# A hybrid block on 8 cores: keys' weights and keys' products moved ahead of the first layer's last chunk

## The chip, the cores and the metric

One Trainium2 chip, all 8 cores, each with its own program instance and no exchange between them. The metric is the time of one execution in microseconds of the slowest core; lower is better.

## What is computed

One block for 512 tokens of 1024 features, in float32. Cut to what matters:

```python
mod = silu(c) @ w_ada + b_ada;  shift, scale, gate = split(mod, 3)
h = rms_norm(x, norm_g) * (1 + scale) + shift
proj = h @ w_in        # x_lru z_lru q k_cmp v_cmp k_slc v_slc k_win v_win gates z_nsa
h_lru = rg_lru(causal_depthwise_conv(x_lru, conv_w, conv_b), ...)  # two 64x64 block products, tanh/exp, a scan over tokens
y_lru = rms_norm(h_lru, g_out_lru) * silu(z_lru)
kc, vc = compress_blocks(k_cmp), compress_blocks(v_cmp)  # two-layer gelu over blocks of 32 tokens
o = g0 * attention(q, kc, vc) + g1 * attention(q, ks, vs) + g2 * attention(q, kw, vw)   # with ALiBi slopes
y_nsa = rms_norm(o, g_out_nsa) * silu(z_nsa)
out = x + gate * (concat([y_lru, y_nsa]) @ w_out)
```

## The kernel before, in words

Each core computes the output of its own 64 tokens; what all tokens need (the LRU's input, the keys and values) every core computes for all 512, in an order of tokens in which its own come last. Nothing but program order on each of the five engines and semaphores orders the work; the order is written out by hand.

**Begin.** SP issues the transfers in one queue: c, small columns, x (four tiles of 128 tokens), then per chunk k of 128 input features (KC = 8) the two parts of the modulation's weights `ada_w` (a ring of 4) and the first layer's weights `a_raw` (a ring of 4, L239 and L242), then `kv_raw` (the keys' and values' weights, two halves of 1 MB, L247), `q_w` (L249), the gate blocks' weights, `w2`, and so on. VectorE normalises x; TensorE transposes it (`turn_x`, L961) into banks B_T = (6, 7, 4, 5); chunks 4 to 7 are transposed late (`turn_late`, within chunks 1, 2, 4 and 5) into banks 6 and 7.

**First layer.** Per chunk k VectorE reduces two modulation products (`modulate`, L656, 128x1024 each), ScalarE writes h in a rounded part `h_hi` (L384) and in full `h_f` (`h_parts`), VectorE the difference `h_lo` (L678); the weights are split likewise into `a_hi` (ScalarE L374, chunks 0 and 7 on VectorE) and `a_lo` (L673). TensorE multiplies 18 times 512 columns per chunk (`product`, L981): six of a_hi and h_hi, six of a_lo and h_hi, six of a_hi and h_lo, into six banks (0 to 3 the LRU's input x_lru, 4 and 5 the input of the compression).

**Keys and values.** Per tile of 128 tokens t, `kv_high(t)` is two products per chunk (h_lo and h_hi with `kv_hi`, L1027 and L1028, 16 in all) and `kv_low(t)` one (L1035, 8 in all). Tile t goes to bank B_KV[t] = (6, 7, 0, 1). ScalarE writes `kv_hi` in four pieces (`kv_half`, L407), VectorE `kv_lo` (L728).

**LRU.** ScalarE copies x_lru from its banks (`lru_out`, L411) and starts the convolution with its newest tap (`newest_tap`, L415); VectorE adds three taps for two tiles of channels at a time (`conv`, L744). Then per tile of channels ct: `gates_of(ct)` on TensorE (8 products of 64x512, L1049), `rg_act(ct)` on ScalarE (three tanh, L442 and L445), `input_gate(ct)` on VectorE (L772), `decay(ct)` on ScalarE (L450, L451, L453). `gates_of(ct)` waits for the convolution (`conv_tap`), and for ct above 0 for `rg_tanh`, that is for rg_act(ct - 1), which reads the same two banks. ScalarE's order is tile_out(0), tile_out(1), rg_act(0), decay(0), rg_act(1), tile_out(2), rg_act(2), decay(1), rg_act(3), tile_out(3), decay(2), the squares of the queries (L468), decay(3). TensorE's order is

```python
        kv_high(0, 0, 4); kv_high(1, 0, 4); kv_high(0, 4, KC); kv_high(1, 4, KC)
        kv_low(0); kv_low(1)
        gates_of(0); kv_high(2); gates_of(1); kv_low(2); kv_high(3, 0, 3)
        gates_of(2); kv_high(3, 3, KC); gates_of(3); kv_low(3)
        q_project(); z_project(0); hidden(0)
```

(here several to a line). `q_project` is L1058. Then come the flips of keys and queries, the scores of eight units with their bias, exponential, transposes and products with the values, with the compression's second layer among them.

**Tail.** The compressed attention's scores `c_s` get their bias and maximum on VectorE (to L908), four exponentials on ScalarE (L546), a normalisation on VectorE (L919) and transposes (L1245); ScalarE copies these to `c_pt` (L553), TensorE multiplies them with vc (L1250). In the same stretch ScalarE writes six scaled identities (`diagonals`, L538) with which TensorE sums the output gate, and squares the LRU's output (`y_sq`, L549); small activations on `root` load a table of functions ahead of their use (L543, L547).

Of the kernel before, what the change touches and what calls it, by code (L numbers as in the profile page):

```python
# [60 lines left out]
def build_program(nc):  # L61
# [57 lines left out]
    sq_out = [sb(f"sq_out{t}", [P, D], r_kv + 4096 * t) for t in range(T)]  # L119
    x_t = sb("x_t", [P, 2, S], r_kv + 20480)  # L120
    kv_raw = [sb(f"kv_raw{n}", [P, 4, 512], r_kv + 8192 * n) for n in range(2)]
# [107 lines left out]
    def sync_program(sp):  # L229
# [4 lines left out]
        for k in range(KC):  # L234

            if k >= ADA_SLOTS:
                sp.wait_ge(mod_step, 2 * (k - ADA_SLOTS + 1))
            for part in (1, 0):
                sp.dma_start(ada_w[k % ADA_SLOTS][:, part], ada[k, part]).then_inc(ada_in[k % ADA_SLOTS][part], 16)  # L239
            if k >= A_RAW:  # L240
                sp.wait_ge(a_lo_ready, k - A_RAW + 1)
            sp.dma_start(a_raw[k % A_RAW][:], w_a[k]).then_inc(a_in[k % A_RAW], 16)  # L242

        sp.wait_ge(x_ss, T)
        sp.wait_ge(c_mm, 1)
        for n in range(2):
            sp.dma_start(kv_raw[n][:].rearrange("p k n -> p (k n)"), w_kv[n]).then_inc(kv_in[n], 16)  # L247
        for n in range(2):
# [89 lines left out]
    def act_program(act):  # L338
# [37 lines left out]
        def h_parts(k):  # L376

            act.wait_ge(turned, k + 1)
            act.wait_ge(s1_ready, k + 1)
            act.wait_ge(mod_step, 2 * k + 2)  # L380
            if k in (2, 3):
                act.wait_ge(x_t_ready, k - 1)
            src = x_t[:, k - 2] if k in (2, 3) else bank(B_T[k % 2])
            sc.activation(h_hi[:, k, :], src, ACT.Identity, bias=mod[:, k, 0:1], scale=s1[:, k:k + 1]).then_inc(h_hi_ready, 1)  # L384
            if k >= H_RING:
                act.wait_ge(h_lo_ready, k - H_RING + 1)
            sc.activation(h_f[k % H_RING][:], src, ACT.Identity, bias=mod[:, k, 0:1], scale=s1[:, k:k + 1]).then_inc(h_ready, 1)
            if k == 0:
                for j in range(2):
                    act.wait_ge(turned, 3 + j)  # L390
                    sc.activation(x_t[:, j], bank(B_T[2 + j]), ACT.Copy).then_inc(x_t_ready, 1)
            act.wait_ge(h_ready, k + 1)
            sc.activation(h_own[:, k, :], h_f[k % H_RING][:, S0:S], ACT.Copy).then_inc(own_ready, 1)
# [4 lines left out]
        h_parts(0)  # L398
        for k in range(1, KC):
            if k < KC - 1:  # L400
                a_high(k)
            h_parts(k)

        def kv_half(n):
# [12 lines left out]

        kv_half(0)
        lru_out(0)
        lru_out(1)  # L420
        kv_half(1)
        newest_tap(0)
# [93 lines left out]
        pt_copy(2)  # L516
        pt_copy(3)
        act.wait_ge(zt_mm, 1)
        sc.activation(z_t[:], bank(B_Z).rearrange("p (z n) -> p z n", z=2), ACT.Tanh, scale=0.5).then_inc(z_tanh, 1)
        act.wait_ge(ht_mm, 1)  # L520
        sc.activation(gl_g[:], bank(B_CB)[:, 0:HID].rearrange("p (m n) -> p m n", m=2), ACT.Copy).then_inc(gt_ready, 1)
        prob(6)
# [19 lines left out]
        diagonals(0)  # L542
        sc.activation(root[:, 3:4], eps[:], ACT.Exp)  # L543
        act.wait_ge(cs_sub, 1)
        for a in range(PAIRS):
            sc.activation(c_s[:, a, :], c_s[:, a, :], ACT.Exp, scale=0.25 ** a, bias=c_max[:, a:a + 1], accum_out=c_den[:, a:a + 1]).then_inc(cs_exp, 1)  # L546
        sc.activation(root[:, 7:8], eps[:], ACT.Sqrt)  # L547
        act.wait_ge(lru_h_ready, CT)
        sc.activation(y_sq[:, 0, :].rearrange("p (c n) -> p c n", c=CT), lru_h[:, :, S0:S], ACT.Square).then_inc(l_sq, 1)  # L549
        diagonals(1)  # L550
        diagonals(2)
        act.wait_ge(ct_mm, 1)
        sc.activation(c_pt[:].rearrange("p k n -> p (k n)"), ps[0:CW, B_CB, :], ACT.Copy).then_inc(cpt_ready, 1)  # L553
        act.wait_ge(l_ss, 1)
        sc.activation(root[:, 0:1], bank(B_SS)[:, 0:1], ACT.Sqrt, scale=1.0 / LRU, bias=eps[:, 0:1]).then_inc(root_l, 1)
# [8 lines left out]
    def dve_program(dve):  # L564
# [100 lines left out]
        def a_low(k):  # L665
# [7 lines left out]
            v.tensor_tensor(a_lo[k % A_HL][:], a_raw[k % A_RAW][:], a_hi[k % A_HL][:].bitcast(F32), ALU.subtract).then_inc(a_lo_ready, 1)  # L673

        def h_low(k):
            dve.wait_ge(h_hi_ready, k + 1)
            dve.wait_ge(h_ready, k + 1)
            v.tensor_tensor(h_lo[:, k, :], h_f[k % H_RING][:], h_hi[:, k, :].bitcast(F32), ALU.subtract).then_inc(h_lo_ready, 1)  # L678
# [28 lines left out]
        for k in range(KC):  # L707
            if k == KC - 1:
                a_high(k)
            a_low(k)  # L710
            if 1 <= k < KC - 1:
                modulate(k + 1, 1)
            h_low(k)
            if k == 0:
                modulate(1, 1)
            if k + 1 < KC:
                scale_column(k + 1)
                modulate(k + 1, 0)
            if k == 0:

                dve.wait_ge(c_tanh, 1)
                link(v.scalar_tensor_tensor(out=c_silu[:], in0=c_t[:], scalar=1.0, in1=c_col, op0=ALU.add, op1=ALU.mult))
                v.tensor_scalar(c_silu[:], c_silu[:], 0.5, None, ALU.mult).then_inc(c_ready, 1)
        link(v.memset(lru_x[:, :, 0:3], 0.0))

        def kv_low_part(n):
            dve.wait_ge(kv_hi_ready, 2 * n + 2)
            v.tensor_tensor(kv_lo[n][:], kv_raw[n][:], kv_hi[n][:].bitcast(F32), ALU.subtract).then_inc(kv_lo_ready, 1)  # L728

# [16 lines left out]

        kv_low_part(0)
        clear_edges(0)
        kv_low_part(1)
        conv(0)  # L750
# [199 lines left out]
    def pe_program(pe):  # L950
# [20 lines left out]
        pe.wait_ge(ident_ready, 1)  # L971
        pe.wait_ge(cb_step, 2)
        for t in range(T):
            pe.wait_ge(x_ready, t + 1)
            for k in range(4):
                last = turn_x(k, t)
                if t == T - 1:
                    last.then_inc(turned, 1)
        def product(k, m, w, h, start=False, stop=False):
            dst = bank(B_X[m] if m < CT else B_CMP[m - CT])  # L980
            return mm(dst, w[k % A_HL][:, m * P:(m + 1) * P], h[:, k, :], start=start, stop=stop)  # L981
# [15 lines left out]

        for k in range(KC):

# [16 lines left out]
            for m in range(WM):  # L1016
                last = product(k, m, a_hi, h_lo, stop=(k == KC - 1))
                if k == KC - 1 and m < CT:
                    last.then_inc(xl_done, 1)
            last.then_inc(a_done, 1)  # L1020

        def kv_high(t, k0=0, k1=KC):
# [51 lines left out]
        def hidden(half):  # L1074
# [9 lines left out]
            return last  # L1084

        kv_high(0, 0, 4)
        kv_high(1, 0, 4)
        kv_high(0, 4, KC)
        kv_high(1, 4, KC)
        kv_low(0)  # L1090
        kv_low(1)
        gates_of(0)
        kv_high(2)
        gates_of(1)
        kv_low(2)
        kv_high(3, 0, 3)
# [255 lines left out]
```

## Time and profile before

| what | us |
|---|---|
| median of 3 runs | 133.87 (133.53 to 134.05) |
| the profiled execution | 133.68 |
| its span, core 7, the slowest | 131.9 |
| spans of all cores | 129.8 to 131.9 |
| TensorE busy with products, core 7 | 116.1 (88%) |
| VectorE busy | 109.7 (83%) |
| ScalarE busy | 89.7 (68%) |
| mean rate of the transfers | 273 GB/s |

Times in the rows below are counted from the span's start. A product of 512 columns is shown with a length of 0.39 us, which is its place in a pipeline; how far two stand apart is what they cost. Where a row ends in brackets, it is the time that the engine was idle before it and what ended that.

### The profile page before, as it was taken

Reading aid. Unit: us, or ns where it says so; the run is one execution under the profiler, and the core shown is the slowest. Engines: PE = TensorE matmul, PEld = TensorE weight load, DVE = VectorE, ACT = ScalarE, POOL = GpSimd, SP = SyncE. Lnnn points to the kernel's source line nnn. Section 1 sums busy time; section 2 is a strip of 40 time slices with the busy share of each in tenths; the row PEclk is TensorE's granted clock in tenths of the full one; section 3 lists DMA queues with packets and bytes.
Section 4 is the critical chain, followed back from the end, with each engine's and each line's share of the span. In section 5 each row is a group of like instructions: output and inputs, shape, how many; then the busy total and the mean of one; then the engine's idle time right before and its main releaser. Section 6 shows DMA issues by size and latency. Waiting matters only on the chain.

```text
span 131.9 us, 2043 instructions; the slowest of 8 cores (129.8 to 131.9 us)
## 1 busy us (share of the span) xinstructions
PE 116.1 (88%) x698; PEld 80.3 (61%) x698; DVE 109.7 (83%) x261; ACT 89.7 (68%) x170; POOL 15.0 (11%) x27
## 2 busy tenths in 40 slices
PE   2800869999999999999999999999999998999680
PEld 1201557888888888888855764666655676753440
DVE  4968789999888993849997998359989999998491
ACT  4099795567427738499267869999634999979400
POOL 6600000000000005800000000003950000000000
PEclk9999999999999999999999999999999999999999
DMA  1999999999999999999999988019999999992002
GB/s 29 231 267 318 334 351 328 324 333 344 320 343 331 353 325 321 327 318 319 383 338 318 350 276 333 7 30 328 286 293 325 316 340 330 284 407 94 0 0 80
DMA packets 7707, 36.06 MB, mean 273 GB/s; under 512 B 1041, under 2 KB 1425, under 8 KB 5394
## 3 DMA queue, kind: packets, MB, share of 16 engines
q1 hardware_dynamic: 7538, 35.81, 83.0%
q10 hardware_dynamic: 160, 0.13, 0.3%
q8 instruction: 5, 0.08, 0.2%
q14 instruction: 4, 0.03, 0.1%
HBM read 35.68 MB, written 0.26 MB: 273 GB/s over the span
## 4 chain that ended last, share of the span: by engine, by line
PE 67%; DVE 12%; DMA 8%; ACT 5%; issue 2%; SPq 2%; DVEq 0%
PE ps L981 27%; DMA ada_w<-ada 8%; PE ps L1027 6%; PE ps L1035 6%; PE ps L1028 6%; PE ps L1069 5%; PE ps L1082 5%; PE ps L1049 3%; PE ps L1058 3%; PE ps L1127 2%; SPq L233 2%; DVE sc_sb L845 1%; PE ps L961 1%; DVE sc_sb L853 1%; PE ps L1139 1%
## 5 line engine op out<-in xcount | busy, mean ns | idle before, releaser
L981 PE MATMUL ps<-h_hl,a_hi 128*128 128x512 f32 x96 | 25.1, 406 | 0.8 <-ACT h_hl L384 0.8
L981 PEld LDWEIGHTS ps<-h_hl,a_hi 128*128 128x128 f32 x96 | 18.7, 196 | 5.2 <-ACT h_hl L384 1.2
L656 DVE CUSTOM_DVE_ANT_0 ada_w<-ada_w,c_b,cols_sb 128x1024 f32<-128x1024 f32 x16 | 20.5, 1282 | 1.4 <-DMA ada_w<-ada 1.3
L981 PE MATMUL ps<-h_hl,a_lo 128*128 128x512 f32 x48 | 14.0, 423 | 0.0
L961 PE MATMUL ps<-ident,xt 128*128 128x128 f32 x32 | 6.6, 351 | 7.5 <-DVE xt L648 6.8
L1027 PE MATMUL ps<-kv_hi,h_hl 128*128 128x512 f32 x32 | 12.7, 397 | 0.0
L1028 PE MATMUL ps<-kv_hi,h_hl 128*128 128x512 f32 x32 | 12.5, 390 | 0.0
L961 PEld LDWEIGHTS ps<-ident,xt 128*128 128x128 f32 x32 | 4.9, 179 | 10.5 <-issue 8.3
L374 ACT ACTIVATE a_hi<-a_raw 128x768 fp32r<-128x768 f32 x6 | 5.1, 848 | 8.9 <-DMA a_raw<-w_a 8.9
L981 PEld LDWEIGHTS ps<-h_hl,a_lo 128*128 128x128 f32 x48 | 9.6, 206 | 2.0
L673 DVE TENSOR_TENSOR a_lo<-a_raw,a_hi 128x768 fp32r<-128x768 f32 x8 | 7.7, 958 | 1.1 <-ACT a_hi L374 0.9
L744 DVE SCALAR_TENSOR_TENSOR lru_h<-lru_x,cols_sb,lru_h 128x512 f32<-128x512 f32 x12 | 8.1, 747 | 0.0
L728 DVE TENSOR_TENSOR kv_lo<-kv_raw,kv_hi 128x2048 fp32r<-128x2048 f32 x2 | 5.0, 2500 | 3.8 <-ACT kv_hi L407 3.8
L325 POOL TENSOR_SCALAR bias<-bias 64x512 f32<-64x512 f32 x2 | 3.0, 1488 | 45.1 <-DVE h_hl L678 45.1
L1035 PE MATMUL ps<-kv_lo,h_hl 128*128 128x512 f32 x32 | 8.0, 397 | 0.0
L1027 PEld LDWEIGHTS ps<-kv_hi,h_hl 128*128 128x128 f32 x32 | 6.0, 188 | 2.9 <-issue 1.6
L492 ACT ACTIVATE sc_sb<-sc_sb,negmax 128x512 f32<-128x512 f32 x8 | 5.7, 720 | 2.8 <-DVE negmax L845 2.8
L1035 PEld LDWEIGHTS ps<-kv_lo,h_hl 128*128 128x128 f32 x32 | 5.9, 188 | 2.8 <-issue 1.6
L1183 PE MATMUL ps<-out_w,y 128*64 128x256 f32 (+1 forms) x48 | 7.4, 453 | 0.0
L778 DVE CUSTOM_DVE_ANT_0 gate_r<-gate_r,c_b 128x1024 f32<-128x1024 f32 x6 | 7.3, 1220 | 0.0
L1082 PE MATMUL ps<-w,cmp_x 128*62 128x256 f32 x64 | 7.3, 381 | 0.0
L384 ACT ACTIVATE h_hl<-ps,mod,s 128x512 fp32r<-128x512 f32 x6 | 4.6, 774 | 3.5 <-DVE mod L656 3.5
(219 smaller groups left out, 243.2 us busy)
## 6 DMA issues: line engine op xcount, KB each, us to landing
ada_w<-ada SPq DMA_DIRECT2D x16, 512.0 KB, 14.6
w<-w SPq DMA_DIRECT2D x2, 2048.0 KB, 31.2
out_w<-w_o SPq DMA_DIRECT2D x4, 1024.0 KB, 20.4
a_raw<-w_a SPq DMA_DIRECT2D x8, 384.0 KB, 15.7
gate_r<-gate_rows SPq DMA_DIRECT2D x3, 1024.0 KB, 16.7
q_w<-w_q SPq DMA_DIRECT2D x2, 1072.0 KB, 24.5
xt<-x_rows SPq DMA_DIRECT2D x4, 512.0 KB, 7.4
kv_raw<-w_kv SPq DMA_DIRECT2D x2, 1024.0 KB, 19.6
```

The costliest lines, as they stand in the source:

```text
L656: v.tensor_tensor_reduce(out=r[:, part], in0=r[:, part], in1=c_b[:], scale=0.5, scalar=b_col[:, part, k:k + 1], op0=ALU.mult, op1=ALU.add, ...
L673: v.tensor_tensor(a_lo[k % A_HL][:], a_raw[k % A_RAW][:], a_hi[k % A_HL][:].bitcast(F32), ALU.subtract).then_inc(a_lo_ready, 1)
L744: v.scalar_tensor_tensor(out=lru_h[:, ct, :], in0=lru_x[:, ct, i:i + S], scalar=cols_a[:, ct, R_CW + i:R_CW + i + 1], in1=lru_h[:, ct, :], ...
L778: v.tensor_tensor_reduce(out=gate_r[n][:, j], in0=gate_r[n][:, j], in1=c_b[:], scale=0.5, scalar=0.0, op0=ALU.mult, op1=ALU.add, accum_out ...
L961: return flip(bank(B_T[k if k < 4 else k % 2])[:, t * P:(t + 1) * P], xt[:, t, k * P:(k + 1) * P], ident[:])
L981: return mm(dst, w[k % A_HL][:, m * P:(m + 1) * P], h[:, k, :], start=start, stop=stop)
L1027: mm(dst, h_lo[:, k, tok], kv_hi[k // 4][:, k % 4, :], start=(k == 0), stop=False)
L1028: mm(dst, h_hi[:, k, tok], kv_hi[k // 4][:, k % 4, :], start=False, stop=False)
L1035: last = mm(dst, h_hi[:, k, tok], kv_lo[k // 4][:, k % 4, :], start=False, stop=(k == KC - 1))
L1069: last = mm(ps[e * HD:e * HD + HD, B_Z, 0:256], h_own[:, k, :], (zn_w, zl_w)[n][k // 4][:, k % 4, e * 256:(e + 1) * 256], start=(k == 0), ...
L1082: last = mm(ps[w * HD:w * HD + 2 * NCMP, B_HID, 0:HID], cmp_x[w][:, var, j8, KV * var:KV * (var + NCMP)], w1[w][:, j, :], start=(j == 0), ...
L1183: last = mm(ps[e * OWN:(e + 1) * OWN, dst, 0:count], y[:, c0 + ct, :], out_w[(c0 + ct) // 2][:, (c0 + ct) % 2, e * 512 + first:e * 512 + f ...
```

## The change

- SP issues the two transfers of `kv_raw` ahead of the transfers of chunk 7 (k = 7) of `ada_w` and `a_raw`, no longer behind them.
- TensorE multiplies chunks 0 to 6, then waits for `h_ready` 7 and `x_t_ready` 3, multiplies chunks 0 to 6 of the keys of tiles 0 and 1, then chunk 7 of the first layer, then chunk 7 of the keys. The keys' bank 7 held the transposed x of chunk 7; ScalarE copies that to a buffer `x_t7` first.
- `kv_high(2)` stands ahead of `gates_of(0)`, behind a wait for `cb_ready` 1, and `kv_low(2)` between `gates_of(0)` and `gates_of(1)`.
- ScalarE writes both halves of `kv_hi` ahead of chunk 7's h. VectorE writes `kv_lo` of the first half, then does chunk 7's modulation.
- TensorE transposes the identity 12 times ahead of the transposes of x, and 4 times behind them.
- ScalarE copies `gl_g` ahead of the tanh of `z_t`; two diagonals go ahead of the exponentials of c_s, `y_sq` ahead of the load of the root's table, `c_pt` ahead of the last two diagonals.

```diff
@@ sync_program
         for k in range(KC):
+            if k == KC - 1:
+                sp.wait_ge(x_ss, T)
+                sp.wait_ge(c_mm, 1)
+                for n in range(2):
+                    sp.dma_start(kv_raw[n][:].rearrange("p k n -> p (k n)"), w_kv[n]).then_inc(kv_in[n], 16)
             if k >= ADA_SLOTS:
                 sp.wait_ge(mod_step, 2 * (k - ADA_SLOTS + 1))
...
-        sp.wait_ge(x_ss, T)
-        sp.wait_ge(c_mm, 1)
-        for n in range(2):
-            sp.dma_start(kv_raw[n][:].rearrange("p k n -> p (k n)"), w_kv[n]).then_inc(kv_in[n], 16)
@@ act_program
-        for k in range(1, KC):
-            if k < KC - 1:
-                a_high(k)
+        for k in range(1, KC - 1):
+            a_high(k)
             h_parts(k)
+        act.wait_ge(turned, KC)
+        sc.activation(x_t7[:], bank(B_T[1]), ACT.Copy).then_inc(x_t_ready, 1)
...
         kv_half(0)
+        kv_half(1)
+        h_parts(KC - 1)
         lru_out(0)
         lru_out(1)
-        kv_half(1)
...
+        act.wait_ge(ht_mm, 1)
+        sc.activation(gl_g[:], bank(B_CB)[:, 0:HID].rearrange("p (m n) -> p m n", m=2), ACT.Copy).then_inc(gt_ready, 1)
         act.wait_ge(zt_mm, 1)
         sc.activation(z_t[:], bank(B_Z).rearrange("p (z n) -> p z n", z=2), ACT.Tanh, scale=0.5).then_inc(z_tanh, 1)
-        act.wait_ge(ht_mm, 1)
-        sc.activation(gl_g[:], bank(B_CB)[:, 0:HID].rearrange("p (m n) -> p m n", m=2), ACT.Copy).then_inc(gt_ready, 1)
...
         sc.activation(root[:, 3:4], eps[:], ACT.Exp)
+        diagonals(1)
         act.wait_ge(cs_sub, 1)
         for a in range(PAIRS):
             sc.activation(c_s[:, a, :], c_s[:, a, :], ACT.Exp, scale=0.25 ** a, bias=c_max[:, a:a + 1], accum_out=c_den[:, a:a + 1]).then_inc(cs_exp, 1)
-        sc.activation(root[:, 7:8], eps[:], ACT.Sqrt)
         act.wait_ge(lru_h_ready, CT)
         sc.activation(y_sq[:, 0, :].rearrange("p (c n) -> p c n", c=CT), lru_h[:, :, S0:S], ACT.Square).then_inc(l_sq, 1)
-        diagonals(1)
-        diagonals(2)
+        sc.activation(root[:, 7:8], eps[:], ACT.Sqrt)
         act.wait_ge(ct_mm, 1)
         sc.activation(c_pt[:].rearrange("p k n -> p (k n)"), ps[0:CW, B_CB, :], ACT.Copy).then_inc(cpt_ready, 1)
+        diagonals(2)
@@ dve_program
-            if 1 <= k < KC - 1:
+            if 1 <= k < KC - 2:
                 modulate(k + 1, 1)
             h_low(k)
+            if k == KC - 2:
+                kv_low_part(0)
+                modulate(k + 1, 1)
...
-        kv_low_part(0)
+        kv_low_part(1)
         clear_edges(0)
-        kv_low_part(1)
         conv(0)
@@ pe_program
         pe.wait_ge(cb_step, 2)
+        for n in range(12):
+            flip(bank(B_X[0])[:, 0:P], ident[:], ident[:])
         for t in range(T):
...
+        for n in range(4):
+            flip(bank(B_X[0])[:, 0:P], ident[:], ident[:])
...
+        pe.wait_ge(h_ready, KC - 1)
+        pe.wait_ge(x_t_ready, 3)
         kv_high(0, 0, 4)
         kv_high(1, 0, 4)
-        kv_high(0, 4, KC)
-        kv_high(1, 4, KC)
+        kv_high(0, 4, KC - 1)
+        kv_high(1, 4, KC - 1)
+        chunk(KC - 1)
+        kv_high(0, KC - 1, KC)
+        kv_high(1, KC - 1, KC)
         kv_low(0)
         kv_low(1)
+        pe.wait_ge(cb_ready, 1)
+        kv_high(2)
         gates_of(0)
-        kv_high(2)
+        kv_low(2)
         gates_of(1)
-        kv_low(2)
         kv_high(3, 0, 3)
```

## Rows read from the trace of the kernel before

**Rows 1.** Cores: span and mean granted clock of TensorE.

```profile
core 1: 131.7 us, clock 0.985
core 7: 131.9 us, clock 1.000
```

**Rows 2.** Chain that ended last, core 7: start us, length us, engine and line.

```profile
18.60 8.00 PE ps L981 x24
26.59 0.44 PE ps L961 x4
...
44.82 10.91 PE ps L981 x48
...
66.61 1.02 PE ps L1049 x8
...
82.52 3.77 PE ps L1058 x32
```

**Rows 3.** Timeline of TensorE, core 7: start, length, operation, idle before.

```profile
12.87 1.94 PE L961 MATMUL ps<-ident,xt 128*128 128x128 f32 x8 [6.76 <-DVE xt L648]
...
18.60 2.07 PE L981 MATMUL ps<-h_hl,a_hi 128*128 128x512 f32 x4 [0.78 <-ACT h_hl L384]
```

**Rows 4.** Timeline of TensorE, core 1, begin to the keys' first product.

```profile
17.82 1.19 PE L981 MATMUL ps<-h_hl,a_hi 128*128 128x512 f32 x4 [1.11 <-ACT h_hl L384]
...
22.78 1.66 PE L981 MATMUL ps<-h_hl,a_hi 128*128 128x512 f32 x6 [0.59 <-ACT h_hl L384]
...
41.65 1.66 PE L981 MATMUL ps<-h_hl,a_hi 128*128 128x512 f32 x6 [0.68 <-ACT h_hl L384]
...
54.49 0.39 PE L1027 MATMUL ps<-kv_hi,h_hl 128*128 128x512 f32 x1
```

**Rows 5.** Timeline of ScalarE, core 7, h of chunks 1 and 5.

```profile
22.73 0.78 ACT L384 ACTIVATE h_hl<-ps,mod,s 128x512 fp32r<-128x512 f32 x1 [0.57 <-DVE mod L656]
...
39.63 0.85 ACT L374 ACTIVATE a_hi<-a_raw 128x768 fp32r<-128x768 f32 x1 [2.52 <-DMA a_raw<-w_a]
40.38 0.77 ACT L384 ACTIVATE h_hl<-ps,mod,s 128x512 fp32r<-128x512 f32 x1
```

**Rows 6.** Issues at 30 to 33.8 us, core 7: KB each, us to landing.

```profile
a_raw<-w_a SPq DMA_DIRECT2D x1, 384.0 KB, 15.6
...
kv_raw<-w_kv SPq DMA_DIRECT2D x1, 1024.0 KB, 18.1
...
kv_raw<-w_kv SPq DMA_DIRECT2D x1, 1024.0 KB, 21.0
```

**Rows 7.** Timeline of core 7, 68 to 80 us: the chain between gate products.

```profile
68.47 1.40 ACT L445 ACTIVATE lru_d<-ps,hb 64x512 f32<-64x512 f32 x2
...
69.90 0.69 DVE L772 SCALAR_TENSOR_TENSOR lru_h<-lru_d,lru_h 128x512 f32<-128x512 f32 x1 [0.84 <-ACT lru_d L445]
...
73.42 1.40 ACT L445 ACTIVATE lru_d<-ps,hb 64x512 f32<-64x512 f32 x2
...
77.02 0.69 ACT L442 ACTIVATE lru_c<-ps,hb 128x512 f32<-128x512 f32 x1 [1.52 <-PE ps L1049]
...
79.39 0.21 PEld L1049 LDWEIGHTS ps<-lru_h,bd 64*64 64x64 f32 x8 [0.37 <-ACT lru_d L445]
```

**Rows 8.** Timeline of core 7, 118 to 124 us: the tail.

```profile
118.29 0.32 ACT L546 ACTIVATE c_s<-c_s,c_max 128x32 f32<-128x32 f32 x1 [0.67 <-DVE c_max L908]
...
119.65 1.28 ACT L547 ACT_TABLE_LOAD   x1
...
120.90 0.61 PE L1245 MATMUL ps<-ident,c_s 128*32 128x128 f32 x4
...
121.36 1.27 ACT L538 ACTIVATE gate_diag<-ident,g_col 128x128 f32<-128x128 f32 x4
...
122.54 0.57 ACT L553 ACTIVATE c_pt<-ps 32x512 f32<-32x512 f32 x1
...
123.16 0.65 PE L1250 MATMUL ps<-c_pt,vc 32*64 32x256 f32 x4 [1.06 <-ACT c_pt L553]
```

More of the change, by code:

```diff
@@ L119, in build_program @@
     sq_out = [sb(f"sq_out{t}", [P, D], r_kv + 4096 * t) for t in range(T)]
-    x_t = sb("x_t", [P, 2, S], r_kv + 20480)
+    x_t, x_t7 = sb("x_t", [P, 2, S], r_kv + 20480), sb("x_t7", [P, S], r_lru + 8256)
     kv_raw = [sb(f"kv_raw{n}", [P, 4, 512], r_kv + 8192 * n) for n in range(2)]
@@ L380, in h_parts @@
             act.wait_ge(mod_step, 2 * k + 2)
-            if k in (2, 3):
-                act.wait_ge(x_t_ready, k - 1)
-            src = x_t[:, k - 2] if k in (2, 3) else bank(B_T[k % 2])
+            if k in (2, 3, KC - 1):
+                act.wait_ge(x_t_ready, min(k - 1, 3))
+            src = x_t[:, k - 2] if k in (2, 3) else x_t7[:] if k == KC - 1 else bank(B_T[k % 2])
             sc.activation(h_hi[:, k, :], src, ACT.Identity, bias=mod[:, k, 0:1], scale=s1[:, k:k + 1]).then_inc(h_hi_ready, 1)
@@ L673, in a_low, with kv_low_part @@
             v.tensor_tensor(a_lo[k % A_HL][:], a_raw[k % A_RAW][:], a_hi[k % A_HL][:].bitcast(F32), ALU.subtract).then_inc(a_lo_ready, 1)
+        def kv_low_part(n):
+            dve.wait_ge(kv_hi_ready, 2 * n + 2)
+            v.tensor_tensor(kv_lo[n][:], kv_raw[n][:], kv_hi[n][:].bitcast(F32), ALU.subtract).then_inc(kv_lo_ready, 1)
         def h_low(k):
@@ L724, in dve_program @@
         link(v.memset(lru_x[:, :, 0:3], 0.0))
-        def kv_low_part(n):
-            dve.wait_ge(kv_hi_ready, 2 * n + 2)
-            v.tensor_tensor(kv_lo[n][:], kv_raw[n][:], kv_hi[n][:].bitcast(F32), ALU.subtract).then_inc(kv_lo_ready, 1)
         def clear_edges(ct0):
@@ L996, in first_chunk, with chunk @@
                 product(0, m, a_lo, h_hi)
-        for k in range(KC):
+        def chunk(k):
             if k == 0:
@@ L1020, in pe_program @@
             last.then_inc(a_done, 1)
+        for k in range(KC - 1):
+            chunk(k)
         def kv_high(t, k0=0, k1=KC):
```

## The prediction

> **What bounds the kernel now.** I read the spans of the cores first: core 7 is the slowest at 131.9 us, core 1 only 0.2 us behind at a mean granted clock of 0.985 [rows 1]. The profiled execution took 133.68 us, so 1.8 us lie outside the span; the median of the three runs, 133.87, is 0.2 above it. Next the chain of work that ended last, in order of time: from 18.60 us to 106 it stays on TensorE. The last 48 products of the first layer take 10.91 us, 0.227 each, and the gate products at 66.61 and the queries' product at 82.52 stand in the same unbroken chain [rows 2]. So moving TensorE's products in this stretch gains nothing; a faster clock, less work or a new wait counts. From 118.29 the chain runs over ScalarE's exponentials and copies, and TensorE waits for the last of these [rows 8].
>
> **Clock at the begin.** On core 7 the first 24 products take 8.00 us [rows 2]; at 0.227 they would be 5.45, so 2.55 us are lost. The first four, 2.07 us with 0.39 of pipeline tail, stand 0.43 apart [rows 3], which is 512 columns at 1.2 GHz; later ones stand 0.227 apart, which is 2.4 GHz. Core 1 is a natural experiment: its first four take 1.19 us, so it was at the high level almost from its first product, after transposes of x alone. But it then waits 0.59 us for h of chunk 1 and 0.68 for h of chunk 5, and starts the keys' products at 54.49 [rows 4], 1.1 to 1.2 us ahead of core 7 (18.60 + its 144 products and 16 transposes: 55.7), of which 0.8 is its earlier first product (17.82 against 18.60). Behind chunk 5 stands a transfer: ScalarE of core 7 too sits 2.52 us until a_raw of chunk 5 lands [rows 5].
>
> So I bound the gain of the fillers by when h arrives. At the high level a chunk takes 18 x 0.227 = 4.09 us, and 0.44 more where four late transposes stand in it [rows 2]. Core 7: h of chunk 1 is written at 22.73 + 0.78 = 23.51 [rows 5]; with 0.17 to TensorE, and 6 x 4.09 + 4 x 0.44 = 26.3 for chunks 1 to 6, chunk 6 ends at 50.0 to 50.1 (a few hundredths more per chunk in practice). It now ends a chunk before 55.7, at 51.5 to 51.6. By h of chunk 5 (40.38 + 0.77 = 41.15 [rows 5]) it would be 41.15 + 0.17 + 2 x 4.09 + 0.44 = 49.9, no tighter. Core 7 gains **1.4 us**, not 2.55. On core 1 h of chunk 5 is the last wait already, so it gains **0**. Eight cold transposes take 1.94 us, 0.22 apart, behind a wait of 6.76 us [rows 3]; twelve fillers are 2.6 us and lie in the last part of that wait, and the four behind the last turn (0.9 us) lie mostly in the wait before the first product, 0.78 us [rows 3]. Cost 0 to 0.1, taken as 0.
>
> The Trainium skill speaks against this part: "TensorE: Matmul & The Clock Gate", Part 4 (PE-mode transpose), says that transposes don't count as busy for the clock in the same way. By that rule the fillers gain nothing. Core 1, at the high level after transposes alone, disagrees [rows 4].
>
> **Keys' weights ahead of chunk 7's.** The two transfers of kv_raw take 18.1 and 21.0 us to land, the a_raw of chunk 7 issued just before them 15.6 [rows 6]: the queue is full and needs about 3.2 us for 1 MB. On SP the two issues move from behind ada and w_a of chunk 7 to ahead of them. Landing now: a_raw 7 at 47.6, kv at 50.7 and 54.2. After: kv at 46.2 and 49.5, ada 7 at 51.1 and 52.7, a_raw 7 at 54. The last byte lands at the same time, so SP's later queue is untouched, except the second w1, whose issue waits for chunk 7's modulation: it is issued 6 us later, behind a queue that is full then too, and is used after 89. Chunk 7's inputs on VectorE and ScalarE: two modulations of 1.28 end at 54.1, h at 55.0, a_hi at 54.8, a_lo at 55.8, h_lo at 56.5. TensorE is free at 50.1, does 28 products of the keys (28 x 0.227 = 6.35) and wants chunk 7's h at 56.5 and h_lo at 59.2. That is hidden with 1.5 us to spare; on a core with later transfers, like core 1, with half of it. Without that cover it costs 0.5. I take 0, as the copy x_t7 on ScalarE falls into its wait for that modulation. Both kernels have the same products, so this part gains nothing by itself.
>
> **The order behind chunk 7.** This decides. Now the 16 products of kv_high(2) lie between gates_of(0) and gates_of(1), eight of kv_low(2) and six of kv_high(3) between 1 and 2. After the change kv_high(2) stands ahead of gates_of(0): behind chunk 7 come 4 products of the keys and 16 of kv_low (4.54 us), while the convolution's fifth tap is done 1.7 + 5 x 0.68 = 5.1 us behind chunk 7; with kv_high(2) gates_of(0) comes at 8.2. That spares a wait of 0.6. But gates_of(ct) waits for rg_tanh of ct - 1, a chain over ScalarE and VectorE. Let g be the start of gates_of(0), now 66.61. Rows 7 give: three tanh until g + 3.26 (68.47 + 1.40); VectorE's product until g + 3.98 (69.90 + 0.69); decay(0) until g + 6.1; three tanh of tile 1 until g + 8.21 (73.42 + 1.40); then 0.25 to TensorE (79.14 to 79.39 at gates_of(3), the one place where it waits for them today, 0.37 [rows 7]). So gates_of(1) can't start before g + 3.5, nor gates_of(2) before g + 8.46.
>
> TensorE after the change: gates_of(0) 1.02 [rows 2], eight products 1.82 + 0.2 for the switch, ready at g + 3.06, a stall of **0.45**; gates_of(1) 1.02 and six products 1.37, ready at g + 5.9, a stall of **2.56**. From g + 8.46: 1.02, ten products 2.5, gates_of(3) at g + 12.0 (its tanh are done at 11.74: no stall) 1.02, kv_low(3) 2.04, the queries' product 3.77 [rows 2]: done at g + 18.85. Today it ends at 82.52 + 3.77 = 86.29 = g + 19.68, with kv_high(2) in it; ahead of g that costs 16 x 0.227 = 3.63. The end moves by 18.85 + 3.63 - 19.68 = **2.8 us**. ScalarE confirms it: today it waits 1.52 us at 77.02 [rows 7]; then it would be busy from g + 1.1 to g + 18.9, where it squares the queries. Nobody absorbs it: the keys' scales, the flips and the scores all start from that product. Lower bound 1.5 (half of the stall hidden by something I don't see), upper 3.5.
>
> **The tail.** Today the exponentials are followed by a table load, 119.65 to 120.93, y_sq, four diagonals, 121.36 to 122.63, and c_pt, for which TensorE waits 1.06 us; c_pt's input L1245 is done at 121.51 [rows 8]. After: two diagonals go ahead of the exponentials, into a wait of 0.67 us (0.7 long: cost 0 to 0.05), y_sq precedes the load, and c_pt starts at 119.65 + 0.30 + 1.28 + 0.20 = 121.45, with L1245 at 121.5 instead of 122.55. The other two diagonals end with c_pt's product, at 122.7. Gain **1.0 us**, bounds 0.8 and 1.1. gl_g ahead of z_t frees a little of TensorE's time, off the chain: 0.
>
> **Sum.** Core 7: 131.9 - 1.4 + 2.8 - 1.0 = 132.3. Core 1: 131.7 - 0 + 2.8 - 1.0 = 133.5. Which core has the late transfers varies, and core 1's lowered clock [rows 1] may not recur; I put the slowest core between, at 133.1. With 1.8 outside the span and 0.2 to the median: **135.1 us**, own range 134.3 to 135.7.
>
> **Rivals.**
> A. The fillers don't lift the clock. For it: core 7 ran sixteen transposes and stayed low until 23.4. Core 7: 131.9 + 2.8 - 1.0 = 133.7, so 135.7. Chance 0.17.
> B. Faster: the whole 2.55 us of lost clock is banked, since h comes as early as TensorE asks. 131.9 - 2.55 + 2.8 - 1.0 = 131.15, so 133.1; it decides from a clock gain of 1.8 us on every core. Against it: core 1's two waits [rows 4]. Chance 0.10.
> C. The stall at gates_of(2) is only half of 2.56: 133.8. Against it the rows of ScalarE themselves. Chance 0.15.
> D. A stall of 2.6 us drops the clock, and the next ten products run at the low level, 10 x 0.2 = 2 us more: 137.1. No stretch of the trace has such a wait amid products. Chance 0.08.
> The forecast has 0.50.
>
> **Numbers.** 0.5% is about what a measurement can tell from no change: 133.2 to 134.5. Slower by more: nearly all of the forecast, A and D, 0.67. Within: C, the forecast's low end and a part of B, 0.25. Faster: 0.08. Range 133.4 to 136.4, leaving out D and most of B.
>
> **What the new profile would show.** First products 0.227 apart on all cores, followed by waits for h; keys' products from about 50.2 and no wait at chunk 7; ahead of the third set of gate products a wait of 2 to 2.6 us for ScalarE's tanh, ahead of the second 0.4; c_pt right behind a table load, and nearly no wait for it. I am wrong if TensorE doesn't wait at the gates, if chunk 7 waits for transfers, or if the start of the keys' products, less the products moved ahead, moves by more than 1.5 us.

## The result and the profile after

The changed kernel is slower: the median is 136.94 us over four executions, 133.7 for the kernel before in the same measurement, ratio 1.0194 [1.014, 1.0249]. The ratio leaves out one disturbed execution of 152.27 us, in which cores 4 and 5 had a mean granted clock of 0.83, and the same disturbance shapes the times of e5 to e8 below (medians 151.2, 148.9, 150.15 and 148.6 for 138.2 of the kernel before), so that of these four only cores at full clock are read. The other three executions took 135.9, 136.33 and 137.55. The profiled one is that of 135.9, with a span of 134.0 us (1.9 outside it). Forecast were 135.1 with a range of 133.4 to 136.4, and 137.1 for rival D: the middle of the three undisturbed executions lies at the upper edge of the range, and the median of all four above it.

The page of the kernel after: the span, TensorE's busy time, its granted clock in 40 slices, and two groups of products (busy, mean ns of one, idle before them and what ended it).

```profile
span 134.0 us, 2079 instructions; the slowest of 8 cores (131.0 to 134.0 us)
PE 118.3 (88%) x714; PEld 81.9 (61%) x714; DVE 109.7 (82%) x261; ACT 90.0 (67%) x171; POOL 16.5 (12%) x27
PEclk9999999999999999999999968999999999999997
L979 PE MATMUL ps<-ident 128*128 128x128 f32 x12 | 2.8, 423 | 5.1 <-DVE c_b L692 5.1
L1061 PE MATMUL ps<-lru_h,bd 64*64 64x512 f32 x32 | 5.0, 706 | 2.5 <-ACT lru_d L448 2.5
```

The gate products (L1061) now have 2.5 us of idle time ahead of them, all ended by ScalarE's tanh, and the row of the granted clock (PEclk, in tenths) has a dip of two slices, 77 to 84 us. The row of L979 is the fillers. The cores, as in [rows 1]:

```profile
core 0: 134.0 us, clock 0.982
core 1: 131.6 us, clock 1.000
core 4: 132.3 us, clock 0.996
core 6: 133.6 us, clock 0.974
```

TensorE's timeline of core 0, the slowest (L990 the first layer, L1039, L1040 and L1047 the keys, L1061 the gates, L1070 the queries, L1268 the product of `c_pt`):

```profile
17.69 0.60 PE L987 MATMUL ps<-ident 128*128 128x128 f32 x4
19.09 1.21 PE L990 MATMUL ps<-h_hl,a_hi 128*128 128x512 f32 x4 [0.80 <-ACT h_hl L385]
...
24.05 1.66 PE L990 MATMUL ps<-h_hl,a_hi 128*128 128x512 f32 x6 [0.54 <-ACT h_hl L385]
...
56.75 0.39 PE L1040 MATMUL ps<-kv_hi,h_hl 128*128 128x512 f32 x1
56.98 1.52 PE L990 MATMUL ps<-h_hl,a_hi 128*128 128x512 f32 x6
...
69.31 1.09 PE L1061 MATMUL ps<-lru_h,bd 64*64 64x512 f32 x8
70.33 2.11 PE L1047 MATMUL ps<-kv_lo,h_hl 128*128 128x512 f32 x8
72.68 1.09 PE L1061 MATMUL ps<-lru_h,bd 64*64 64x512 f32 x8 [0.24 <-ACT lru_d L448]
...
77.62 1.78 PE L1061 MATMUL ps<-lru_h,bd 64*64 64x512 f32 x8 [2.26 <-ACT lru_d L448]
79.33 0.80 PE L1039 MATMUL ps<-kv_hi,h_hl 128*128 128x512 f32 x1
79.92 0.63 PE L1040 MATMUL ps<-kv_hi,h_hl 128*128 128x512 f32 x1
80.35 0.63 PE L1039 MATMUL ps<-kv_hi,h_hl 128*128 128x512 f32 x1
...
81.71 0.40 PE L1039 MATMUL ps<-kv_hi,h_hl 128*128 128x512 f32 x1
...
82.73 1.09 PE L1061 MATMUL ps<-lru_h,bd 64*64 64x512 f32 x8
...
125.31 0.65 PE L1268 MATMUL ps<-c_pt,vc 32*64 32x256 f32 x4
```

Read from the top: behind the fillers the first four products take 1.21 us, the high level, against 2.07 on core 7 before [rows 3], and TensorE then waits 0.54 us for h of chunk 1. Chunk 7 (56.98) follows the last early product of the keys 0.23 us on, so without a wait. The second gate set waits 0.24 us and the third 2.26. Then comes what no core showed in this stretch before: the gate set takes 1.78 us instead of 1.09, and the next keys' products stand 0.43 apart (79.92, 80.35), which is the low level, until about 81.5. The mean granted clock from 76 to 82 us is 0.72 on core 0 and 1.00 on core 4. (At the begin only the distance of the products tells the level: core 7 before has a granted clock of 1.00 from 18 to 22 us, with its products 0.43 apart.) The same stretch of core 4, after the same wait:

```profile
77.49 1.09 PE L1061 MATMUL ps<-lru_h,bd 64*64 64x512 f32 x8 [2.26 <-ACT lru_d L448]
78.51 0.50 PE L1039 MATMUL ps<-kv_hi,h_hl 128*128 128x512 f32 x1
78.85 0.39 PE L1040 MATMUL ps<-kv_hi,h_hl 128*128 128x512 f32 x1
79.08 0.39 PE L1039 MATMUL ps<-kv_hi,h_hl 128*128 128x512 f32 x1
...
84.07 3.83 PE L1070 MATMUL ps<-q_w,h_own 128*64 128x268 f32 x32
```

Core 4 keeps the high level. From the third set to the queries' product it takes 84.07 - 77.49 = 6.58 us, core 0 85.80 - 77.62 = 8.18: the drop costs **1.6 us**. It is there on cores 0, 2 and 6. From the queries' product to the end all eight cores take 48.1 to 48.3 us, so what is lost ahead of it isn't made good.

The chain of work that ended last, core 0, between the second set and the third (start, length, engine and line; L453 and L454 are `decay(0)`, L445 and L448 `rg_act(1)`):

```profile
73.39 0.81 ACT lru_d L453
74.20 0.72 ACT lru_x L454
...
75.48 0.67 ACT lru_c L445
76.17 0.69 ACT lru_d L448
76.89 0.69 ACT lru_d L448
77.62 1.78 PE ps L1061 x8
```

That is the chain of [rows 7], and for its last 2.26 us TensorE has nothing to do beside it.

**Where the 2.1 us between the two slowest cores are** (134.0 against 131.9). Counted to the start of the queries' product, which was at 82.45 us on core 7 before (82.52 in the chain [rows 2]) and is at 85.80 on core 0 now: the begin up to the end of the 144 products and late transposes comes 0.86 earlier (50.63 + 4.08 = 54.71 for 55.57), the stalls add 2.60 and the drop 1.6, together 3.34. From there to the end it is 48.2 us for 49.45: 1.25 less, the tail. 3.34 - 1.25 = 2.1. ScalarE's timeline of core 0 at the tail:

```profile
120.58 0.68 ACT L541 ACTIVATE gate_diag<-ident,g_col 128x128 f32<-128x128 f32 x2
121.63 0.32 ACT L550 ACTIVATE c_s<-c_s,c_max 128x32 f32<-128x32 f32 x1 [0.37 <-DVE c_max L913]
...
122.86 0.40 ACT L552 ACTIVATE y_sq<-lru_h 128x256 f32<-128x256 f32 x1
123.28 1.28 ACT L553 ACT_TABLE_LOAD   x1
...
124.69 0.57 ACT L555 ACTIVATE c_pt<-ps 32x512 f32<-32x512 f32 x1
125.16 0.68 ACT L541 ACTIVATE gate_diag<-ident,g_col 128x128 f32<-128x128 f32 x2
```

From the first exponential to `c_pt` it is 3.06 us, before 122.54 - 118.29 = 4.25 [rows 8], and the wait for `c_pt` ahead of TensorE's product is gone.

### The profile page after: what moved, and what is told of

Its sections match the earlier page's. It is cut to its first block, busy times and chain, and to the rows that moved or that the text cites. A ratio compares the mean times of both kernels' runs of the same rounds, so it can differ in the third digit from the quotient of the medians.

```text
span 133.0 us, 2079 instructions; the slowest of 8 cores (131.0 to 134.0 us)
## 1 busy us (share of the span) xinstructions
PE 117.8 (89%) x714; PEld 82.5 (62%) x714; DVE 109.6 (82%) x261; ACT 89.7 (67%) x171; POOL 15.9 (12%) x27
## 4 chain that ended last, share of the span: by engine, by line
PE 60%; DVE 13%; ACT 9%; DMA 8%; issue 5%; SPq 2%; DVEq 0%; ACTq 0%
PE ps L990 26%; DMA ada_w<-ada 8%; PE ps L1081 5%; PE ps L1094 5%; PE ps L1047 4%; PE ps L1039 4%; PE ps L1040 4%; PE ps L1070 3%; ACT lru_d L448 2%; PE ps L1145 2%; DVE gate_r L783 2%; SPq L233 2%; PE ps L1061 2%; DVE sc_sb L850 1%; PE ps L966 1%
## 5 line engine op out<-in xcount | busy, mean ns | idle before, releaser
L990 PE MATMUL ps<-h_hl,a_hi 128*128 128x512 f32 x96 | 24.8, 402 | 0.8 <-ACT h_hl L385 0.8
L990 PEld LDWEIGHTS ps<-h_hl,a_hi 128*128 128x128 f32 x96 | 18.6, 195 | 5.0 <-ACT h_hl L385 1.0
L990 PE MATMUL ps<-h_hl,a_lo 128*128 128x512 f32 x48 | 13.7, 416 | 0.0
L1039 PE MATMUL ps<-kv_hi,h_hl 128*128 128x512 f32 x32 | 12.7, 396 | 0.0
L1040 PE MATMUL ps<-kv_hi,h_hl 128*128 128x512 f32 x32 | 12.5, 390 | 0.0
L326 POOL TENSOR_SCALAR bias<-bias 64x512 f32<-64x512 f32 x2 | 5.0, 2514 | 51.5 <-DVE h_hl L685 51.4
L990 PEld LDWEIGHTS ps<-h_hl,a_lo 128*128 128x128 f32 x48 | 9.3, 200 | 1.9
L750 DVE SCALAR_TENSOR_TENSOR lru_h<-lru_x,cols_sb,lru_h 128x512 f32<-128x512 f32 x12 | 8.1, 746 | 1.3 <-ACT lru_h L417 1.2
L1047 PE MATMUL ps<-kv_lo,h_hl 128*128 128x512 f32 x32 | 8.0, 397 | 0.0
L1039 PEld LDWEIGHTS ps<-kv_hi,h_hl 128*128 128x128 f32 x32 | 6.0, 188 | 2.8 <-issue 1.6
L1047 PEld LDWEIGHTS ps<-kv_lo,h_hl 128*128 128x128 f32 x32 | 5.8, 188 | 2.8 <-issue 1.6
L966 PE MATMUL ps<-ident,xt 128*128 128x128 f32 x32 | 5.8, 322 | 1.3 <-ACT xt L358 1.3
L1040 PEld LDWEIGHTS ps<-kv_hi,h_hl 128*128 128x128 f32 x32 | 6.0, 188 | 1.2
L979 PE MATMUL ps<-ident 128*128 128x128 f32 x12 | 2.8, 423 | 4.3 <-DVE c_b L692 4.3
L685 DVE TENSOR_TENSOR h_hl<-h_f,h_hl 128x512 fp32r<-128x512 f32 x8 | 5.5, 688 | 1.3 <-ACT h_f L388 1.3
```

The lines of the kernel that those rows point to most:

```text
L750: v.scalar_tensor_tensor(out=lru_h[:, ct, :], in0=lru_x[:, ct, i:i + S], scalar=cols_a[:, ct, R_CW + i:R_CW + i + 1], in1=lru_h[:, ct, :], ...
L966: return flip(bank(B_T[k if k < 4 else k % 2])[:, t * P:(t + 1) * P], xt[:, t, k * P:(k + 1) * P], ident[:])
L1039: mm(dst, h_lo[:, k, tok], kv_hi[k // 4][:, k % 4, :], start=(k == 0), stop=False)
L1040: mm(dst, h_hi[:, k, tok], kv_hi[k // 4][:, k % 4, :], start=False, stop=False)
L1047: last = mm(dst, h_hi[:, k, tok], kv_lo[k // 4][:, k % 4, :], start=False, stop=(k == KC - 1))
```

## Experiments

My theory after the result: two stalls of 2.6 us made by order and late chunk, and on top of them a drop of the clock behind the longer one, which the slowest of eight cores nearly always has. Rivals: the stalls alone (no effect of the clock), and a cost elsewhere, in the begin or the transfers. The first four kernels ran on a chip whose granted clock was about 0.81 for most of the stretch from 30 to 75 us in all four traces: products stood 0.263 us apart there, and the kernel before took 142.44 (25 executions). The second four ran on another chip. The last four ran on a chip where the kernel before took 134.23 (13 executions).

**e1_old_gates: the old order of gates and keys, all else as changed.** Its four lines on TensorE:

```diff
-        kv_high(2)
         gates_of(0)
-        kv_low(2)
+        kv_high(2)
         gates_of(1)
+        kv_low(2)
         kv_high(3, 0, 3)
```

> The changed kernel with one part undone: gates_of(0) stands ahead of kv_high(2) again and kv_low(2) behind gates_of(1), as before the change; chunk 7, transfers, fillers and tail stay as changed. Theory of the order (the prediction's: the order of the gate products makes the stall): the waits ahead of gate products fall from 0.2 + 2.3 us to about 0.8 ahead of the first set and 0 to 0.4 later, the end moves back by 2 us or more, no core loses its clock; 132 to 133 us. Rival, theory of the late chunk (chunk 7 now ends 6.35 us later beside the keys' products, and with it the convolution on VectorE, which must end before its product for the first gates): about 0.8 us of wait ahead of the first set, then 1.5 us ahead of the third whatever the order, the end only 0.4 us earlier if the clock holds; 134.3 to 135.5 us.

Measured 141.36, ratio 0.9927 [0.9894, 0.996]. There is no wait above 0.2 us ahead of any gate set: with products 0.263 apart the second set comes 5.6 us behind the first on five of eight cores (4.89 before at full clock), so TensorE's slower work covers the chain. That settles nothing for the full clock; it was run again (e6).

**e2_keep_clock: 18 transposes of the identity within the long wait**, in a bank that the next product starts afresh.

```diff
         gates_of(1)
+        for n in range(18):
+            flip(bank(B_KV[3])[:, 0:P], ident[:], ident[:])
         kv_high(3, 0, 3)
```

> The changed kernel, and 18 transposes of the identity (0.11 us each at the high level, 2.0 us) between gates_of(1) and kv_high(3, 0, 3), so that TensorE is busy for most of its wait ahead of gates_of(2), which stays as long. Theory of the dropped clock: no core runs the third set of gate products at 1.8 to 2.0 us (three of eight did in the changed kernel), and the slow cores gain 1.6 us: 134.3 to 135.2 us. Rival (the loss of those cores has another cause, or the stall alone makes the whole loss): the third set is slow on some cores as before and the time stays at 136 to 137 us.

143.15, ratio 1.0048 [1.0012, 1.0083]. The transposes fill the wait, and no core drops to the low level behind them; but the changed kernel itself was not run on this chip, so there is nothing to hold that against. Inconclusive, and run again (e9).

**e3_tail_only: the kernel before with ScalarE's tail alone**, and with it `gl_g` ahead of the tanh of `z_t` (not shown here, nor is the unchanged line of `y_sq`).

```diff
+        diagonals(1)
         act.wait_ge(cs_sub, 1)
...
-        sc.activation(root[:, 7:8], eps[:], ACT.Sqrt)
...
-        diagonals(1)
-        diagonals(2)
+        sc.activation(root[:, 7:8], eps[:], ACT.Sqrt)
         act.wait_ge(ct_mm, 1)
...
+        diagonals(2)
```

> The kernel before with the reordering of ScalarE alone: gl_g ahead of z_t, two diagonals ahead of the exponentials, y_sq ahead of the load of the table, c_pt ahead of the last two diagonals. My theory: TensorE's wait for c_pt falls from 1.06 us to near 0 and the whole is 1.0 us faster, 132.7 us. Rival: the wait moves on to the last diagonals or to VectorE's sums, 133.4 or more.

141.49 (four executions, no interval) for 142.44: 0.95 us less, and the wait for `c_pt` is gone from TensorE's waits. That agrees with the term of 1.0, without an interval that would prove it.

**e4_fill_only: the kernel before with the 12 and 4 fillers alone.**

> The kernel before with the sixteen transposes of the identity alone (12 ahead of the transposes of x, 4 behind). My theory: nearly all cores run their first products 0.227 us apart and then wait 0.5 to 1.5 us for h of chunk 1 or later chunks; the keys' products start 0 to 1.4 us earlier by core, the slowest core gains 0.2 to 1.0: 132.9 to 133.5 us. Rival, the whole lost clock is banked: 2 us or more, 131.7 us. Rival, transposes don't lift the clock: no change, 133.7 us.

142.25, ratio 0.9981 [0.9944, 1.0018]: nothing that can be measured. More cores begin at the high level, and they then wait 0.5 to 0.9 us for h.

**e5_after_again: the changed kernel once more.**

> The changed kernel itself, as the reference of the other three on this chip. If the chip grants TensorE the full clock: 2.3 us of wait ahead of the third set of gate products, some cores with that set at 1.8 to 2.0 us, ratio to the kernel before 1.015 to 1.025. If the chip grants about 0.81 from 30 to 75 us (as in runs 1 to 4), the products last longer, so the same chain of ScalarE and VectorE is covered better: wait near 1 us, ratio 1.00 to 1.01.

The mechanism repeats: waits of 0.23 and 2.26 us on every core at full clock. The low level behind the longer one is on cores 0, 2 and 7; there the queries' product starts 8.15 to 8.17 us behind the third set, on the other five 6.57 to 6.61.

**e6_old_gates_again: e1's edit at the full clock.**

> The changed kernel with gates_of(0) ahead of kv_high(2) again and kv_low(2) behind gates_of(1). Theory of the order: no wait above 0.4 us from the second set of gate products on, 2 us or more faster than the changed kernel. Theory of the late chunk: a wait of 0.8 us ahead of the first set and of 1.5 ahead of the third at the full clock, 0.4 us faster where the clock holds, up to 2 us where a core of the changed kernel loses its clock.

Timeline of core 0, TensorE, then VectorE and ScalarE (L750 the convolution of two tiles, L777 `input_gate(0)`, L453 `decay(0)`):

```profile
65.72 1.09 PE L1061 MATMUL ps<-lru_h,bd 64*64 64x512 f32 x8 [0.47 <-DVE lru_h L750]
...
70.58 1.09 PE L1061 MATMUL ps<-lru_h,bd 64*64 64x512 f32 x8
...
76.18 1.09 PE L1061 MATMUL ps<-lru_h,bd 64*64 64x512 f32 x8 [1.09 <-ACT lru_d L448]
...
66.38 4.07 DVE L750 SCALAR_TENSOR_TENSOR lru_h<-lru_x,cols_sb,lru_h 128x512 f32<-128x512 f32 x6
...
71.22 0.69 DVE L777 SCALAR_TENSOR_TENSOR lru_h<-lru_d,lru_h 128x512 f32<-128x512 f32 x1
...
71.94 0.82 ACT L453 ACTIVATE lru_d<-lru_c,n4sp 128x512 f32<-128x512 f32 x1 [2.92 <-DVE lru_h L777]
```

Measured from the end of chunk 6, the queries' product starts 32.62 us on; it was 30.96 before (26.88 + chunk 7's 4.08) and is 33.56 after. So the old order gives back 0.94 of the 2.60 us and 1.66 stay. Here another engine holds: chunk 7 now ends 5.2 us ahead of the first gate set, before it was 11.0, so ScalarE's copies and the convolution begin later. `input_gate(0)` stands behind the second convolution (to 70.4) and comes 5.5 us behind the first gate set, 3.36 before [rows 7]; ScalarE waits 2.92 us for it, and with it the tanh for which the third set waits. The new order hides just this convolution, by `kv_high(2)` ahead of the gates, and pays with the bare chain on ScalarE. In the two orders tried with chunk 7 late, one or the other wait is there.

**e7_decay_late: `decay(0)` behind `rg_act(1)` on ScalarE**, to take 2.1 us out of the chain to the third set.

```diff
         rg_act(0)
-        decay(0)
         rg_act(1)
+        decay(0)
```

> The changed kernel with one move on ScalarE: rg_act(1) ahead of decay(0), nothing else. My theory (TensorE's wait ahead of gates_of(2) is the chain tanh, product on VectorE, decay, tanh): the chain loses the product's 0.75 us and decay's 2.1, rg_act(1) follows gates_of(1) directly and ends at g + 6.7, so the wait falls from 2.3 to 0.8 us and no core loses its clock there; the end is 1.5 us earlier, 3 where the clock was lost. Rival (something else holds gates_of(2), the convolution's taps for instance): the wait stays at 2.3 us.

TensorE of core 0:

```profile
72.82 1.09 PE L1061 MATMUL ps<-lru_h,bd 64*64 64x512 f32 x8 [0.24 <-ACT lru_d L448]
...
76.14 1.09 PE L1061 MATMUL ps<-lru_h,bd 64*64 64x512 f32 x8 [0.64 <-ACT lru_d L448]
...
80.89 1.09 PE L1061 MATMUL ps<-lru_h,bd 64*64 64x512 f32 x8 [1.17 <-ACT lru_d L448]
```

The wait went from 2.26 to 0.64, and 1.17 us of it came back ahead of the fourth set; the queries' product starts 33.17 us behind the keys', only 0.39 earlier. I had expected 1.5. ScalarE has no slack in this stretch: what `decay(0)` no longer delays ahead of `rg_act(1)` it delays ahead of `rg_act(2)`. None of the six cores at full clock in this stretch dropped its level.

**e8_fill_tail: the kernel before with the fillers and the tail.**

> The kernel before with the two parts that I expect to gain: sixteen transposes at the begin and the reordering of ScalarE's tail; the keys' weights and products and the gate products stay as before. My theory: the two gains add, 1.0 us of the tail and 0 to 1.0 of the clock: ratio 0.985 to 0.993, faster than both kernels. Rival: the tail's wait takes in what the begin gains, ratio 0.993 as for the tail alone.

The cores at full clock, 2 and 3, have spans of 129.2 and 128.5, the gates stand as before and without waits. For a ratio it was run again (e11).

**e9_keep_clock_again: e2's edit at the full clock.**

> The changed kernel and 18 transposes of the identity between gates_of(1) and kv_high(3, 0, 3). Read on cores at the full granted clock. So far 6 of 16 such cores of the changed kernel lost the high level at the third set of gate products (1.6 us each), after a wait of 2.3 us. Theory of the dropped clock: with TensorE busy for 2.0 of those 2.3 us no core loses it, the queries' product starts 6.6 us behind the third set on all; about 1.6 us faster than the changed kernel where that had a dropped core: 134.3 to 135.2 us at the full clock. Rival (the level falls for another reason): some cores still start it 8.2 us behind.

TensorE of core 0 (L1115 the transposes):

```profile
73.93 2.19 PE L1115 MATMUL ps<-ident 128*128 128x128 f32 x18
...
77.85 1.09 PE L1061 MATMUL ps<-lru_h,bd 64*64 64x512 f32 x8 [0.33 <-ACT lru_d L448]
78.87 0.50 PE L1039 MATMUL ps<-kv_hi,h_hl 128*128 128x512 f32 x1
79.20 0.39 PE L1040 MATMUL ps<-kv_hi,h_hl 128*128 128x512 f32 x1
```

The third set starts no earlier against the first (8.30 us, after 8.31), so ScalarE's chain is the same and only TensorE's idle time is filled. All eight cores keep the high level. 135.40 (134.69 to 135.88, ten executions), ratio 1.0087 [1.0051, 1.0124]; the changed kernel beside it (e12) 136.59. The two intervals overlap (e12 has 1.008 to 1.0216), so the 1.2 us between the medians would not show the drop's price by themselves; the traces show the drop on five of eight cores of e12 and on none here. What is left is the forecast's 135.1, as a ratio 1.0092.

**e10_move_only: the moved weights, chunk and gates, without fillers and tail.**

> The kernel before with the move alone: keys' weights and 28 keys' products ahead of chunk 7, kv_high(2) ahead of gates_of(0), kv_low(2) behind it; no fillers, the tail as before. My theory: waits of 0.2 and 2.3 us ahead of the second and third set of gate products, nothing gained, so 2.8 us slower than before, 4.4 where the slowest core loses its clock: ratio 1.02 to 1.035. Rival (the move gives back something of its own, as chunk 7's h comes off the path): ratio below 1.015.

138.6, 135.76, 138.53 and 138.6 us for 134.23; four so far apart have no useful interval. Two cores of the profiled execution:

```profile
core 0: 134.0 us, clock 1.000
...
core 4: 136.8 us, clock 0.988
```

Both have the wait of 2.26 us; core 4 has the products 0.43 apart behind it (with cores 1, 2 and 7), core 0 not. In the execution of 135.76 all eight cores have a mean clock of 1.000 and spans of 132.9 to 134.0; in each of the other three, four cores lie at 0.981 to 0.988. So it seems that no core dropped in the one of 135.76, of which no trace was kept. It is 1.5 above the kernel before, less than the 2.6 us of the stalls; over the mean of the eight cores the spans are 2.1 longer (133.5 for 131.3). The rest is open, and so is why the other three are 2.8 us longer when a drop costs 1.6: that the move gives back something of its own isn't excluded.

**e11_fill_tail_again.**

> The kernel before with the sixteen transposes and ScalarE's tail alone. No wait ahead of gate products, as in the kernel before; the tail 1.0 us shorter, the begin 0 to 1.4 by core: ratio 0.985 to 0.993. Rival: only the tail counts on the slowest core, 0.992 to 0.994.

132.09 (132.03 to 132.18), ratio **0.9842 [0.98, 0.9884]**: faster than both kernels. ScalarE and TensorE of core 7 at the tail, where the table load now stands ahead of `c_pt` at once:

```profile
118.43 1.28 ACT L550 ACT_TABLE_LOAD   x1
...
119.83 0.57 ACT L552 ACTIVATE c_pt<-ps 32x512 f32<-32x512 f32 x1
...
120.46 0.65 PE L1254 MATMUL ps<-c_pt,vc 32*64 32x256 f32 x4
```

From the queries' product to the end the tail gives 1.2 us. The rest of the 2.1 between the medians is in the begin or elsewhere: the traces give 0.1 to 0.3 to the keys' first product (mean 54.35 for 54.48, latest 55.24 for 55.57). Some 0.6 to 0.8 is not accounted for, and no trace of the kernel before was kept on this chip.

**e12_after_third: the changed kernel, beside e9 to e11.**

> The changed kernel, as the reference on this chip for the three others. Ratio to before 1.014 to 1.025 at the full clock, with some cores at the low level behind the third set of gate products; at a granted clock of about 0.81 in the stretch from 30 to 75 us 1.00 to 1.01.

136.59 (135.45 to 137.81), ratio 1.0148 [1.008, 1.0216]. Waits as before, five of eight cores drop (0, 1, 2, 3 and 6).

## Why the prediction was right or wrong

**What bounds the kernel: right.** TensorE's chain has no gap up to 106 us, so every wait put into it comes out at the end: behind the queries' product no core of the changed kernel makes any of it good (48.1 to 48.3 us on all eight).

**Stalls at the gates: right in place and size.** Against the first set, the second starts at 3.37 (predicted 3.5), the third at 8.31 (8.46), the fourth at 11.82 (12.0) on every core that keeps its clock. The queries' product comes 2.60 us later (2.8). Rival C, half of the longer stall, did not come.

**"This decides", said of the order: half right.** e6 shows that with the old order 1.66 of the 2.60 us stay, through chunk 7's later end and VectorE. The prediction priced the convolution at 0.6 in the old order; it had not followed `input_gate(0)`, which stands behind the second convolution on VectorE, and there a second wait of 1.09 arises. The new order alone, with chunk 7 in its old place, was not run.

**Clock behind the stall: wrong, and this is the step that failed.** Rival D, 0.08, had the size about right (2 us estimated, 1.6 measured) and the chance wrong. The reason given, that no stretch of the trace has such a wait, spoke neither for nor against it. Over the changed kernel's three traces and e10's, 15 of 32 cores dropped behind the wait of 2.26 us (8 of 16 in the traces of the result and of e12); with transposes in the wait (e9) 0 of 8, with waits of at most 1.2 us (e6 and e7) 0 of 10. And the metric is the slowest of eight: if each core drops one time in two, independently, at least one does in all but 0.4% of executions. (They are hardly independent, as e10's 135.76 suggests.) In all four traces the slowest core is one that dropped. The metric loses less than 1.6, since another core is then nearly as slow: without the drops the slowest spans would be 1.0 us shorter in the result, 1.4 in e12 and 1.6 in e5 and e10. So D belonged into the sum with 1.0 to 1.6, which gives 136.1 to 136.7; measured were 136.33 as the middle of the undisturbed ones and 136.94 over all four.

**Clock at the begin: 1.4 us on core 7, mis-sized.** The fillers do lift the level, against rival A: six of eight cores start their products high, before one of eight; over all kept traces the first four take 1.2 us on 68 of 88 cores with the fillers and on 2 of 24 without them. But from the first product to the keys' first (in the old order) it is 36.21 us on average, 36.40 before. The prediction took its 1.4 from core 7, which with 36.97 was the worst of eight; five others needed 36.1 to 36.3 though they too began low, since they then did not wait for h. The arrival of h sets this stretch, as was said for core 1. Core 7 after the change started at the low level (first four in 2.07 us). The latest start of the keys' products came 0.3 us earlier.

**Chunk 7 hidden: right.** 56.98 follows 56.75 without a wait; TensorE was predicted there at 50.1 + 6.35 = 56.45. From the keys' first product to the first gate set, chunk 7 between them, it is the same 18.7 us on all eight cores.

**Tail: right**, 1.2 for 1.0. `c_pt` starts 3.06 us behind the first exponential, 4.25 before; that is the whole 1.2, so moving `gl_g` shows no gain, as was said.

**The sum.** Its stalls, its cover for chunk 7 and its tail held. e9, which takes out the clock's drop alone, gives 1.0087, the forecast's 1.0092. That is in part luck, by misses that offset each other. The begin gave 0.3 on the slowest core where the mean of the sum's two cores had 0.7; against it the stalls cost 0.2 less and the tail gave 0.2 more. And the 131.7 of core 1, from which the sum took its slower case, held 0.9 us that belong to none of its terms: in the trace before, cores 0 and 1 were granted 0.81 from about 121 us on and took 50.33 us from the queries' product to the end, the other six 49.3 to 49.5. Without that the sum has 132.6 for core 1 and a forecast near 134.6.

On the clock the prediction had weighed core 1's rows against a rule of the Trainium skill ("TensorE: Matmul & The Clock Gate", Part 4, PE-mode transpose: transposes don't count as busy in the same way). The runs bear out the rows: with transposes alone ahead of them, the first four products took 1.2 us on six of eight cores and 2.07 on core 7, and in e9 transposes in the wait kept the high level on eight of eight. Where the two differ the measurement decides.

## What to carry to other kernels

Work moved from behind a chain of dependences to ahead of it no longer covers the chain. So before moving independent products forward, write down, for every wait behind their old place, when its last input is ready, through every engine's program order. A wait within a stretch of products costs more than its length when the clock falls behind it, and on a metric of the slowest core a chance per core of one in two is nearly a certainty for the kernel; so either keep such waits short or fill them. Take the parts of a change one at a time: here two parts (fillers and tail) alone gave 0.984, and with the third it was 1.015 beside them.

## What the runs showed that I had not expected

- Behind a wait of 2.26 us amid products, products ran 0.43 us apart instead of 0.23 on 15 of 32 cores, for 1.6 us in all; with 18 transposes in that wait on none of 8.
- Sixteen transposes of an identity ahead of the first product brought it to the high level on six of eight cores, and in e4, where they were the only edit, no gain could be measured: the cores then waited 0.5 to 0.9 us for h.
- One chip granted about 0.81 of the clock for most of the stretch from 30 to 75 us (products 0.263 apart), 142.44 us for the kernel before. There the old order of gates had no wait above 0.2 us, which at full clock has 0.47 and 1.09 us: whether such a wait shows depended on the clock that the chip granted.
